# First pass of a sorted mixture-of-experts layer: rows gathered by one-hot products straight into transposed form, and the expert list made ahead of the rank selection

## The chip, the cores and the metric

The kernel is one program on 1 core of a Trainium2 chip (one NeuronCore with its engines TensorE, VectorE, ScalarE, GpSimd and SyncE, and 16 DMA engines). The metric is the time of one execution on the device in microseconds, the median over runs. In the rows PE is TensorE's matmul, PEld its weight load, DVE is VectorE, ACT ScalarE, POOL GpSimd, and SPq SyncE's queue of issued transfers.

## The reference, cut to what matters

Two decoder layers over 512 tokens of width 1024. Layer 0 has a state-space and a gated recurrent mixer, layer 1 has latent attention; each is followed by a mixture of experts, which the change touches:

```python
def hierarchical_moe(h, w_group, b_group, w_expert, b_expert, w1, w3, w2):
    g_logits = hf @ w_group + b_group                  # 8 groups
    g_sel = argmax(g_logits)                           # top-1 group
    e_logits = (hf @ w_expert + b_expert).reshape(n_tok, 8, 8)
    top_vals, top_idx = top_k(e_logits of that group, 2)
    gates = p_g[:, None] * softmax(top_vals)
    expert_id = g_sel * 8 + top_idx                    # 64 experts
    # tokens sorted by expert, padded; then for each expert
    y = (silu(xb @ w1[e]) * (xb @ w3[e])) @ w2[e]      # 1024 -> 256 -> 1024
    out[token] += gate * y
```

Everything is float32. The three matrices of one expert are 1 MiB each, and all 64 experts of both layers are read: this is most of the 447.84 MB that the page counts for all queues.

## The kernel before, in words

The instructions of each engine are written out by hand, in one order per engine, and engines meet on semaphores. Every engine works its list strictly in the written order, so a wait holds back all that stands behind it on that engine.

A mixture layer is done in NP = 19 passes. A pass takes one block of 128 rows: two strips of 64 rows or four strips of 32 rows, each strip with an expert of its own. Pass 0 is always the experts 0 and 1, whose strips are known before routing; of the other experts only those of index below 6 have fixed places. From turn 6 on, which expert is loaded when depends on the routing: VectorE works out the place (`turn_of`) of each expert by its token count, turns it into the list `elist`, and SyncE reads this list by `value_load` before it issues the weight loads. A pass on TensorE is: `te_rows` (8 transposes that bring the block's 128 x 1024 rows, `xin`, into the form `xtr` with the width on the partitions), `te_up` (w1 and w3), `te_hidden` (2 transposes), `te_down` (w2), and `te_combine` (one-hot products that add the result to the rows of x). The weights lie in 7 slots for w1 and w3 (`ring`, `wbuf`, `extra`, `region_a`) and 6 for w2; a slot is loaded again when `s_up` or `s_dn` says that the pass that used it is over. SyncE issues the loads in a fixed order, each behind its wait.

The rows of passes 1 to 18 are gathered by GpSimd with an indirect DMA from `hrow` in HBM, by the indices `blkidx`. Pass 0 doesn't wait for that. Before routing is complete its rows are gathered on TensorE: VectorE makes one-hot matrices `oh0[:, c, :]` (token of chunk c by slot of the block) from the ranks of the experts 0 and 1 (line 1390), and 8 products at line 1331 (4 chunks c by 2 halves of the width, 128 x 512 each) make the block with rows on the partitions. ScalarE copies it from PSUM to `xin[0]` (line 1511), `te_rows` transposes it (line 1554), and ScalarE copies the two halves to `xtr` (lines 1649 and 1653). `te_up` begins when the first half is there. On TensorE's list the order is: ranks (lines 1319 and 1321), counts (1325), products (1331), the list as a row (1335, waits for `s_ec`), transposes (1554), `te_up` (1569), tables (`places_tensor`, line 1341, waits for `s_hot`), `te_hidden`, `te_down`.

On VectorE the order behind the one-hots is: rank selection `of_choice(rk8, ...)`, counts, `turns`, `expert_list` (its last instruction, line 1457, signals `s_ec`), `of_choice(code8, ...)`, the copy of the list to `elist` (line 1424, waits for TensorE's 1335 by `s_er`, and signals SyncE by `s_el`), gates, and the destinations up to the one-hots `hot_s` (line 1440, signals `s_hot`). From TensorE's tables come `blkidx` (line 1462) and, with them, GpSimd's first gather for pass 1 (line 1534).

Of the kernel before, what the change touches and what calls it, by code (L numbers as in the profile page):

```python
# [9 lines left out]
ACT = mybir.ActivationFunctionType  # L10
AX = mybir.AxisListType

P = 128
D = 1024
T = 512
TC = T // P
# [81 lines left out]
def hybrid_decoder(nc, a, out):  # L98
    ctx = ExitStack()
    with ctx:  # L100
# [14 lines left out]
        extra = sb("extra", [P, 4096])  # L115
        smalls = sb("smalls", [P, 922])
        scr = sb("scr", [P, 2944])
# [14 lines left out]
        def small(n):  # L132
            s = smalls[:, spot[0]:spot[0] + n]
            spot[0] += n
            assert spot[0] <= 922
            return s
# [1129 lines left out]
        s_hst = sem("s_hst")  # L1266
        s_oh0, s_fr, s_fre = sem("s_oh0"), sem("s_fr"), sem("s_fre")
        s_hot, s_tab, s_dst = sem("s_hot"), sem("s_tab"), sem("s_dst")
# [23 lines left out]
        def route_tensor(l):  # L1292
# [34 lines left out]

            for nh in range(2):
                for c in range(TC):
                    TE.wait_ge(s_oh0, TC * l + c + 1)  # L1330
                    last = TE.matmul(ps[:, 2 + nh, :], oh0[:, c, :], h[:, c, nh * 512:(nh + 1) * 512],
                                     start=c == 0, stop=c == TC - 1)
                last.then_inc(s_fr, 1)
            TE.wait_ge(s_ec, l + 1)
# [28 lines left out]
        def route_vector(l):  # L1363
# [29 lines left out]

            of_choice(rk8, rk.rearrange("p c (g e) -> p c g e", g=NG))
            V.wait_ge(s_rc, 2 * l + 2)
            vlink(V.tensor_copy(cnts, ps[:, 5, 0:NE]))
            turns(l)
            expert_list(l)
            places(l)

        def turns(l):

            late, row, two = (con[:, i:i + NE] for i in (C_LATE, C_ROW, C_WIDE))
            stt(e1, cnts, CAP + 0.5, late, ALU.is_gt, ALU.mult)
# [5 lines left out]
            tt(e3, e3, e1, ALU.subtract)  # L1410
            tt(turn_of, e3, tcount[:, 0:NE], ALU.add)
            stt(wide, turn_of, STATIC + HEAVY - 0.5, two, ALU.is_lt, ALU.mult)
            ts(e1, turn_of, float(STATIC + HEAVY), ALU.min, 32.0, ALU.mult)
# [6 lines left out]
        def places(l):  # L1420

            of_choice(code8, by_expert(e1))
            V.wait_ge(s_er, l + 1)
            V.tensor_copy(elist[:, :], ps[0:1, 7, 0:NE]).then_inc(s_el, 1)
            gates(l)
# [79 lines left out]
        def route_scalar(l):  # L1505
            S.wait_ge(s_gu, l + 1)
            S.activation(t8e, t8, ACT.Exp).then_inc(s_re, 1)
            S.activation(v1, vd, ACT.Exp).then_inc(s_re, 1)
            for nh in range(2):
                S.wait_ge(s_fr, 2 * l + nh + 1)  # L1510
                S.activation(xin[0][:, nh * 512:(nh + 1) * 512], ps[:, 2 + nh, :], ACT.Copy).then_inc(s_fre, 1)

# [32 lines left out]
        def te_rows(n):  # L1545

            l, q = n // NP, n % NP
            if q:
                TE.wait_ge(s_xi[q % 2], 16 * (NP // 2 * l + (q + 1) // 2))
                TE.wait_ge(s_xte, 2 * n)  # L1550
            else:
                TE.wait_ge(s_fre, 2 * l + 2)
            for k in range(KC):
                last = TE.transpose(ps[:, k // 4, (k % 4) * ROWS:(k % 4 + 1) * ROWS], xin_block(q % 2, k), ident)  # L1554
                if k % 4 == 3:
                    last.then_inc(s_xtp, 1)
# [64 lines left out]
        def moe_tensor(l):  # L1621
            te_rows(NP * l)
            for q in range(NP):
# [155 lines left out]
        def moe_sync(l):  # L1779
# [3 lines left out]
            for q in range(NP):  # L1783
# [7 lines left out]
                for t, e in todo:  # L1791
                    if t == 6:
                        SP.wait_ge(s_fr, 2 * l + 2)
                        SP.wait_ge(s_hst, 64 * l + 64)
                    else:
                        SP.wait_ge(s_up, NP * l + PASS_AT[up_before(t)] + 1)
# [356 lines left out]
```

## Time and profile before

| | us |
|---|---|
| median of 3 runs | 1486.84 (1486.44 to 1490.22) |
| the profiled execution's own time | 1481.65 |
| its span | 1479.8 |
| PE busy | 1248.4 (84%) |
| DVE busy | 626.1 (42%) |
| ACT busy | 255.4 (17%) |
| mean DMA rate | 303 GB/s |
| mean granted clock of TensorE | 0.936 |

The span is the profiled stretch of that one execution; what lies around it is 1481.65 - 1479.8 = 1.85 us. The first mixture layer stands from about 215 to 717 us of the span and the second from about 971 to 1478 us. Busy shares are means over stages with different limits; the prediction reads the stages by themselves. The granted clock has two levels, 1.00 (2.4 GHz) and half of it (1.2 GHz); a number between is the mean over a stretch.

### The profile page before, as it was taken

Reading aid. Unit: us, or ns where it says so; the run is one execution under the profiler, and the core shown is the slowest. Engines: PE = TensorE matmul, PEld = TensorE weight load, DVE = VectorE, ACT = ScalarE, POOL = GpSimd, SP = SyncE. Lnnn points to the kernel's source line nnn. Section 1 sums busy time; section 2 is a strip of 40 time slices with the busy share of each in tenths; the row PEclk is TensorE's granted clock in tenths of the full one; section 3 lists DMA queues with packets and bytes.
Section 4 is the critical chain, followed back from the end, with each engine's and each line's share of the span. In section 5 each row is a group of like instructions: output and inputs, shape, how many; then the busy total and the mean of one; then the engine's idle time right before and its main releaser. Section 6 shows DMA issues by size and latency. Waiting matters only on the chain.

```text
span 1479.8 us, 16884 instructions
## 1 busy us (share of the span) xinstructions
PE 1248.4 (84%) x6452; PEld 577.3 (39%) x6452; DVE 626.1 (42%) x1212; ACT 255.4 (17%) x508; POOL 79.8 (5%) x81
## 2 busy tenths in 40 slices
PE   6989998996975965968899889999996777877777
PEld 5556454332322322323464556463332222222232
DVE  7998125633332322423415584155533233232233
ACT  5246111000000000000335553111000000000000
POOL 2014001000000000000000000001000000000000
PEclk9999999999898997988999999999998988988989
DMA  6101938899999999999410305358999999999996
GB/s 226 57 2 39 398 125 310 341 420 419 421 420 420 421 420 420 420 405 387 169 57 1 128 1 240 129 199 302 392 420 421 419 421 421 419 420 420 418 395 242
DMA packets 78131, 447.84 MB, mean 303 GB/s; under 512 B 10591, under 2 KB 12783, under 8 KB 29536
## 3 DMA queue, kind: packets, MB, share of 16 engines
q1 hardware_dynamic: 69536, 428.54, 71.1%
q0 software_dynamic: 6496, 11.84, 2.3%
q10 hardware_dynamic: 2016, 6.34, 1.1%
q8 instruction: 54, 0.88, 0.2%
q14 instruction: 29, 0.24, 0.0%
HBM read 451.06 MB, written 6.29 MB: 309 GB/s over the span
## 4 chain that ended last, share of the span: by engine, by line
PE 49%; DMA 34%; DVE 9%; SPq 4%; issue 2%; ACT 1%; DVEq 0%; POOLq 0%; ACTq 0%
DMA ring<-in_moe_w 20%; PE ps L1569 18%; DMA region_a<-in_moe_w 12%; PE ps L1606 4%; PE ps L463 4%; SPq L1761 3%; PE ps L906 3%; PE ps L1595 2%; PE ps L926 2%; PE ps L336 2%; PE ps L930 2%; PE ps L452 2%; PE ps L412 2%; DMA con<-in_p_const 1%; PE ps L980 1%
## 5 line engine op out<-in xcount | busy, mean ns | idle before, releaser
L1569 PE MATMUL ps<-ring,region_b 128*32 128x512 f32 (+1 forms) x1216 | 308.4, 671 | 98.1 <-DMA ring<-in_moe_w 58.9
L1606 PE MATMUL ps<-region_b 128*128 128x512 f32 x576 | 256.8, 599 | 1.4 <-ACT region_b L1666 1.4
L1684 DVE TENSOR_TENSOR x<-ps,x 128x512 f32<-128x512 f32 x288 | 199.1, 691 | 53.5 <-PE ps L1606 50.1
L1695 DVE TENSOR_TENSOR scr<-scr,ps 128x256 f32<-128x256 f32 x38 | 16.0, 421 | 468.4 <-ACT scr L1659 468.4
L1569 PE MATMUL ps<-wbuf,region_b 128*32 128x512 f32 x288 | 151.6, 688 | 61.9 <-DMA ring<-in_moe_w 61.9
L1569 PEld LDWEIGHTS ps<-ring,region_b 128*32 128x32 f32 (+1 forms) x1216 | 81.7, 131 | 253.1 <-issue 250.5
L1606 PEld LDWEIGHTS ps<-region_b 128*128 128x128 f32 x576 | 106.7, 190 | 151.8 <-issue 148.3
L1569 PE MATMUL ps<-extra,region_b 128*32 128x512 f32 x288 | 151.7, 688 | 0.0
L1595 PE MATMUL ps<-ring,scr 128*32 128x512 f32 (+1 forms) x704 | 132.6, 602 | 15.1 <-DVE scr L1701 15.1
L1569 PE MATMUL ps<-region_a,region_b 128*32 128x512 f32 x256 | 137.5, 700 | 0.0
L1659 ACT ACTIVATE scr<-ps 128x256 f32<-128x256 f32 x38 | 14.6, 383 | 458.2 <-PE ps L1569 458.2
L1569 PEld LDWEIGHTS ps<-wbuf,region_b 128*32 128x32 f32 x288 | 34.3, 125 | 122.1 <-issue 122.1
L1595 PE MATMUL ps<-wbuf,scr 128*32 128x512 f32 (+1 forms) x320 | 72.6, 596 | 7.1 <-DVE scr L1701 7.1
L1653 ACT ACTIVATE region_b<-ps 128x512 f32<-128x512 f32 x38 | 22.7, 597 | 260.4 <-PE ps L1554 260.4
L1595 PEld LDWEIGHTS ps<-ring,scr 128*32 128x32 f32 (+1 forms) x704 | 33.8, 117 | 67.2 <-issue 46.8
L1708 DVE COPY region_b<-ps 128x512 f32<-128x512 f32 x38 | 26.3, 692 | 78.7 <-PE ps L1595 78.7
L336 PE MATMUL ps<-region_b,wbuf 128*128 128x512 f32 x128 | 55.8, 594 | 0.0
L1666 ACT ACTIVATE region_b<-ps 128x512 f32<-128x512 f32 x38 | 22.7, 597 | 156.8 <-PE ps L1595 156.8
L471 DVE TENSOR_TENSOR x<-ps,x 128x512 f32<-128x512 f32 x16 | 11.1, 692 | 90.8 <-PE ps L463 46.3
L1534 POOL DMA_INDIRECT scr<-hrow,blkidx x18 | 18.1, 1005 | 441.9 <-PE ps L1554 376.3
L1534 POOL DMA_INDIRECT region_b<-hrow,blkidx x18 | 18.0, 1000 | 338.4 <-PE ps L1554 337.8
L336 PEld LDWEIGHTS ps<-region_b,wbuf 128*128 128x128 f32 x128 | 24.1, 190 | 30.0 <-issue 29.9
(319 smaller groups left out, 1589.8 us busy)
## 6 DMA issues: line engine op xcount, KB each, us to landing
ring<-in_moe_w SPq DMA_DIRECT2D x232, 1024.0 KB, 22.0
wbuf<-in_moe_w SPq DMA_DIRECT2D x76, 1024.0 KB, 22.7
extra<-in_moe_w SPq DMA_DIRECT2D x36, 1024.0 KB, 20.9
region_a<-in_moe_w SPq DMA_DIRECT2D x32, 1024.0 KB, 23.3
ring<-in_moe_w SPq DMA_DIRECT2D x16, 512.0 KB, 9.8
wbuf<-in_ev_w_in SPq DMA_DIRECT2D x3, 2048.0 KB, 15.3
wbuf<-in_ev_w_out SPq DMA_DIRECT2D x2, 2048.0 KB, 14.8
hrow<-region_a ACTq DMA_DIRECT2D x8, 512.0 KB, 10.4
```

The costliest lines, as they stand in the source:

```text
L336: last = TE.matmul(ps[:, bank, :], w[:, k, m * P:(m + 1) * P], hT[:, k, :], start=k == 0, stop=k == KC - 1)
L412: TE.matmul(ps[:, 4 + (n + 2) % 4, :], gT[:, k, (n // 2) * P:(n // 2 + 1) * P], wout0[n % 2][:, MT + k, :], start=k == 0, stop=False)
L452: last = TE.matmul(ps[:, 4 + (n + 2) % 4, :], ya[:, k, (n // 2) * P:(n // 2 + 1) * P], wout0[n % 2][:, k, :], start=False, stop=k == MT - 1)
L463: last = TE.matmul(ps[:, 4 + (n + 2) % 4, :], lhs(k, n // 2), wout[n % 2][:, k, :], start=k == 0, stop=k == KC - 1)
L906: last = TE.matmul(ps[:, 4 * n + c, 0:HW], hT[:, k, c * P:(c + 1) * P], win[n][:, k, :], start=k == 0, stop=k == KC - 1)
L926: last = TE.matmul(bank, cT[:, k, cc], wuq[:, k, n * 512:(n + 1) * 512], start=k == 0, stop=k == 2)
L1534: G.indirect_dma_start(xin[q % 2], None, hrow[l], bass.IndirectOffsetOnAxis(ap=blkidx[:, b:b + 1], axis=0), bounds_check=T - 1, oob_is_err ...
L1569: last = TE.matmul(ps[r, 2, :], xtr[:, k, r], up_weights(UP_SLOT[t], k), start=k == 0, stop=k == KC - 1)
L1595: last = TE.matmul(ps[r, 6 + nh, :], hidT[:, f, r], w2[t % SLOTS][:, at:at + 512], start=f == 0, stop=f == FC - 1)
L1606: TE.matmul(ps[:, SUMS[i % 4], :], back[:, i // 2, :], yo[:, (i % 2) * 512:(i % 2 + 1) * 512], start=True, stop=True).then_inc(s_cb, 1)
L1684: V.tensor_tensor(xs, ps[:, SUMS[i % 4], :], xs, ALU.add).then_inc(s_ca, 1)
L1761: nc.sync.dma_start(w13[b][:, n, :], src).then_inc(s, 16)
```

## The change

The products at line 1331 exchange their operands. Before, the one-hot matrix was held in the array and 512 columns of h were streamed, which gives rows on the partitions. Now a 128 x 128 block of h is held and the one-hot's 128 columns are streamed, which gives the transposed block at once: 8 blocks k of the width by 4 chunks c, 32 products of 128 x 128, written to the PSUM banks 0 and 1 where the transposes wrote before. The 8 products, ScalarE's two copies of line 1511 and the 8 transposes of pass 0 go. VectorE's counts, the first part of `turns` and `expert_list` move ahead of the rank selection; the rest of `turns` is a function of its own, `slots`; and the copy to `elist` moves ahead of `of_choice(code8, ...)`. The tile `smalls` grows from 922 to 936 columns, none of which is used.

```diff
-            for nh in range(2):
+            for k in range(KC):
                 for c in range(TC):
-                    TE.wait_ge(s_oh0, TC * l + c + 1)
-                    last = TE.matmul(ps[:, 2 + nh, :], oh0[:, c, :], h[:, c, nh * 512:(nh + 1) * 512],
-                                     start=c == 0, stop=c == TC - 1)
-                last.then_inc(s_fr, 1)
+                    if k == 0:
+                        TE.wait_ge(s_oh0, TC * l + c + 1)
+                    last = TE.matmul(ps[:, k // 4, (k % 4) * ROWS:(k % 4 + 1) * ROWS], h_block(c, k), oh0[:, c, :],
+                                     start=k % 4 == 0 and c == 0, stop=k % 4 == 3 and c == TC - 1)
+                if k % 4 == 3:
+                    last.then_inc(s_xtp, 1)
             TE.wait_ge(s_ec, l + 1)
             TE.matmul(ps[0:1, 7, 0:NE], ecol[0:NE, :], ident[0:NE, 0:NE], start=True, stop=True).then_inc(s_er, 1)
...
-            of_choice(rk8, rk.rearrange("p c (g e) -> p c g e", g=NG))
             V.wait_ge(s_rc, 2 * l + 2)
             vlink(V.tensor_copy(cnts, ps[:, 5, 0:NE]))
             turns(l)
             expert_list(l)
+            slots(l)
+            of_choice(rk8, rk.rearrange("p c (g e) -> p c g e", g=NG))
+            V.wait_ge(s_er, l + 1)
+            V.tensor_copy(elist[:, :], ps[0:1, 7, 0:NE]).then_inc(s_el, 1)
             places(l)
...
             tt(turn_of, e3, tcount[:, 0:NE], ALU.add)
+
+        def slots(l):
+
+            row, two = (con[:, i:i + NE] for i in (C_ROW, C_WIDE))
             stt(wide, turn_of, STATIC + HEAVY - 0.5, two, ALU.is_lt, ALU.mult)
...
             of_choice(code8, by_expert(e1))
-            V.wait_ge(s_er, l + 1)
-            V.tensor_copy(elist[:, :], ps[0:1, 7, 0:NE]).then_inc(s_el, 1)
             gates(l)
...
             S.activation(v1, vd, ACT.Exp).then_inc(s_re, 1)
-            for nh in range(2):
-                S.wait_ge(s_fr, 2 * l + nh + 1)
-                S.activation(xin[0][:, nh * 512:(nh + 1) * 512], ps[:, 2 + nh, :], ACT.Copy).then_inc(s_fre, 1)
...
         def moe_tensor(l):
-            te_rows(NP * l)
...
                     if t == 6:
-                        SP.wait_ge(s_fr, 2 * l + 2)
+                        SP.wait_ge(s_xtp, 2 * NP * l + 2)
                         SP.wait_ge(s_hst, 64 * l + 64)
```

On TensorE, between the counts (L1325) and the tables (L1341), the list before reads (ps is PSUM, region_a holds h, region_b the one-hots and `xtr`):

```order
L1325 MATMUL ps<-scr,con 128x64 x4
L1331 MATMUL ps<-region_a,region_b 128x512 [waits s_oh0] x8
L1335 MATMUL ps<-con,smalls 1x64 [waits s_ec]
L1554 MATMUL ps<-con,region_b 128x128 [waits s_fre]
L1554 MATMUL ps<-con,region_b 128x128 x7
L1569 MATMUL ps<-ring,region_b 64x512 [waits s_w131,s_w130,s_xte]
```

The same place with the change, where lines have moved by one or two (L1332 for L1331, L1337 for L1335, L1570 for L1569, L1343 for L1341):

```order
L1325 MATMUL ps<-scr,con 128x64 x4
L1332 MATMUL ps<-region_b,region_a 128x128 [waits s_oh0] x4
L1332 MATMUL ps<-region_b,region_a 128x128 x28
L1337 MATMUL ps<-con,smalls 1x64 [waits s_ec]
L1570 MATMUL ps<-ring,region_b 64x512 [waits s_w131,s_w130,s_xte]
L1570 MATMUL ps<-ring,region_b 64x512 x7
```

The transposes are gone, 8 wide products are 32 narrow ones, and the list's product still stands behind all of them. The first four, one for each chunk, each wait for their own one-hot.

On VectorE, the place where `turns` ended, with the rows of `expert_list` (64x64 and 64x1) now in the middle of it:

```order
 L570 TENSOR_TENSOR scr<-scr,con 128x64 [waits s_v]
-L579 SCALAR_TENSOR_TENSOR scr<-scr,con 128x64 [waits s_v]
+L574 TENSOR_SCALAR scr<-scr,con 64x64 [waits s_v]
+L570 TENSOR_TENSOR scr<-scr,con 64x64 [waits s_v]
+L1464 TENSOR_REDUCE smalls<-scr 64x1 [waits s_v]
+L579 SCALAR_TENSOR_TENSOR scr<-scr,con 128x64
```

What moved is `expert_list`, ahead of the seven instructions of `slots` (and, with the counts, ahead of the rank selection). A little further on, VectorE's list up to the copy of the list (`elist`) and to `of_choice(code8, ...)`, which begins with the last row:

```order
 L579 SCALAR_TENSOR_TENSOR scr<-scr 128x64 [waits s_v]
-L574 TENSOR_SCALAR scr<-scr,con 64x64 [waits s_v]
-L570 TENSOR_TENSOR scr<-scr,con 64x64 [waits s_v]
-L1457 TENSOR_REDUCE smalls<-scr 64x1 [waits s_v]
+L570 TENSOR_TENSOR scr<-ps,scr 128x256 [waits s_v]
+L1358 TENSOR_REDUCE scr<-scr 128x32 [waits s_v]
+L570 TENSOR_TENSOR scr<-scr 128x64 [waits s_v]
+L1360 TENSOR_REDUCE smalls<-scr 128x8 [waits s_v]
+L1403 CAST elist<-ps 1x64 [waits s_er,s_v]
 L570 TENSOR_TENSOR scr<-scr 128x256
```

The rank selection (four rows) now stands last before the copy of the list, and the copy, which waits for TensorE, stands ahead of `of_choice(code8, ...)` and all that follows it, where it stood behind it.

## Rows read from the trace of the kernel before

**Rows 1.** The page, shares of the chain that ended last, by line
```profile
DMA ring<-in_moe_w 20%; PE ps L1569 18%; DMA region_a<-in_moe_w 12%; PE ps L1606 4%; PE ps L463 4%; SPq L1761 3%; PE ps L906 3%; PE ps L1595 2%; PE ps L926 2%; PE ps L336 2%; PE ps L930 2%; PE ps L452 2%; PE ps L412 2%; DMA con<-in_p_const 1%; PE ps L980 1%
```

**Rows 2.** The chain in order of time, 240 to 345: start us, us, what
```profile
242.42 0.27 PE ps L1335 x2
...
244.02 7.09 PE ps L1569 x32
...
254.33 5.16 DMA scr<-hrow,blkidx
...
277.25 3.65 PE ps L1595 x16
280.91 7.00 PE ps L1569 x64
...
327.40 13.15 DMA ring<-in_moe_w
```

**Rows 3.** Windows: stretch, us, busy of PE, PEld, DVE, ACT, POOL, clock, DMA share, GB/s
```profile
276.00:280.00 4.00, 3.41 (x20) 1.51 (x21) 1.96 (x5) 0.60 (x1) 1.00 (x1) 1.00 0.32 100
...
284.00:288.00 4.00, 4.00 (x41) 1.07 (x30) 1.98 (x6) 0.02 (x1) 0.00 (x0) 1.00 1.01 422
```

**Rows 4.** Timeline of SP's queue, layer 0: start us, us, what
```profile
245.77 0.83 SPq L1761 DMA_DIRECT2D region_a<-in_moe_w  x2
...
280.95 0.81 SPq L1766 DMA_DIRECT2D ring<-in_moe_w  x2
```

**Rows 5.** Timeline of DVE, layer 0: start us, us, what, idle before and its releaser
```profile
234.02 1.87 DVE L1390 TENSOR_SCALAR region_b<-con,smalls,scr 128x64 f32<-128x64 f32 x8
235.81 0.41 DVE L570 TENSOR_TENSOR scr<-ps,scr 128x256 f32<-128x256 f32 x1
...
237.41 0.22 DVE L1396 COPY scr<-ps 128x64 f32<-128x64 f32 x1
...
239.87 0.23 DVE L579 SCALAR_TENSOR_TENSOR scr<-scr,con 128x64 f32<-128x64 f32 x1
...
241.62 0.25 DVE L574 TENSOR_SCALAR scr<-scr,con 64x64 f32<-64x64 f32 x1
...
242.29 0.41 DVE L570 TENSOR_TENSOR scr<-scr 128x256 f32<-128x256 f32 x1
...
243.94 0.21 DVE L1424 CAST elist<-ps 1x64 int32<-1x64 f32 x1
...
248.40 1.23 DVE L1440 TENSOR_TENSOR region_b<-con,smalls 128x1024 f32<-128x1024 f32 x1
```

**Rows 6.** Timeline of PE, layer 0
```profile
234.61 7.13 PE L1331 MATMUL ps<-region_a,region_b 128*128 128x512 f32 x16
...
251.04 1.98 PE L1341 MATMUL ps<-region_b 128*128 128x38 f32 x16
```

**Rows 7.** Line 980, products of 128x128 with 128*128 weights: durations ns min/median/max
```profile
L980 PEld LDWEIGHTS ps<-extra,region_a x160: 190/192/334, 854.5 to 914.7; 128*128 128x128 f32 x160
L980 PE MATMUL ps<-extra,region_a x160: 274/276/422, 854.6 to 914.8; 128*128 128x128 f32 x160
```

**Rows 8.** Timeline of PE in the attention: two groups of line 980
```profile
882.07 1.50 PE L980 MATMUL ps<-extra,region_a 128*128 128x128 f32 x12
...
907.01 3.29 PE L980 MATMUL ps<-extra,region_a 128*128 128x128 f32 x16
```

**Rows 9.** Windows, columns as in rows 3
```profile
215.00:227.00 12.00, 11.87 (x100) 11.36 (x99) 4.82 (x8) 4.78 (x8) 4.66 (x8) 1.00 0.85 325
...
905.00:911.00 6.00, 4.45 (x26) 4.48 (x27) 1.88 (x6) 2.44 (x5) 0.00 (x0) 0.72 0.94 356
```

**Rows 10.** The chain in order of time, layer 1
```profile
1006.80 1.92 PE ps L1341 x16
1009.78 5.86 DMA scr<-hrow,blkidx
```

**Rows 11.** Timeline of PE, layer 1: `te_down` of pass 0
```profile
1009.51 5.35 PE L1595 MATMUL ps<-ring,scr 128*64 128x512 f32 x16 [0.52 <-DVE scr L1701]
```

More of the change, by code:

```diff
@@ L115, in hybrid_decoder @@
         extra = sb("extra", [P, 4096])
-        smalls = sb("smalls", [P, 922])
+        smalls = sb("smalls", [P, 936])
         scr = sb("scr", [P, 2944])
@@ L134, in small @@
             spot[0] += n
-            assert spot[0] <= 922
+            assert spot[0] <= 936
             return s
@@ L1266, in hybrid_decoder @@
         s_hst = sem("s_hst")
-        s_oh0, s_fr, s_fre = sem("s_oh0"), sem("s_fr"), sem("s_fre")
+        s_oh0 = sem("s_oh0")
         s_hot, s_tab, s_dst = sem("s_hot"), sem("s_tab"), sem("s_dst")
@@ L1398, in route_vector @@
             expert_list(l)
+            slots(l)
+            of_choice(rk8, rk.rearrange("p c (g e) -> p c g e", g=NG))
+            V.wait_ge(s_er, l + 1)
+            V.tensor_copy(elist[:, :], ps[0:1, 7, 0:NE]).then_inc(s_el, 1)
             places(l)
         def turns(l):
-            late, row, two = (con[:, i:i + NE] for i in (C_LATE, C_ROW, C_WIDE))
+            late = con[:, C_LATE:C_LATE + NE]
             stt(e1, cnts, CAP + 0.5, late, ALU.is_gt, ALU.mult)
@@ L1547, in te_rows @@
             l, q = n // NP, n % NP
[L1548 to L1552, printed above, removed]
+            TE.wait_ge(s_xi[q % 2], 16 * (NP // 2 * l + (q + 1) // 2))
+            TE.wait_ge(s_xte, 2 * n)
             for k in range(KC):
```

## The prediction

> **What bounds the kernel now.** I read the shares of the chain that ended last first [rows 1]: the waits for expert weights (`ring` and `region_a` from `in_moe_w`) are 32% of the span and `te_up` (L1569) 18%. So both mixture layers are limited by weights and products by turns, and the change works only in the routing ahead of the first pass. The question is what a microsecond won there is worth at the end of the layer. The chain in order of time [rows 2] answers it for layer 0: the product of the list L1335 at 242.42, `te_up` of pass 0 at 244.02, GpSimd's gather for pass 1 from 254.33 and 5.16 us long, `te_down` of pass 1 at 277.25, ending at 280.91. Then come passes bound by TensorE until 327.40, where the first wait for weights stands, 13.15 us. The windows [rows 3] show the transfers nearly idle at 276 to 280 (100 GB/s) and at full rate from 284 on (422 GB/s). Between them is the issue at 280.95 [rows 4], which had waited for `te_down` of pass 1. From there on the layer is bytes by rate. What is moved before that idle stretch ends doesn't count in bytes; what counts is when `te_down` of pass 1 ends, and that hangs by a stiff chain on the start of the first gather. An earlier start of turn 6's load (245.77 in [rows 4]) gains nothing by itself.
>
> **Products.** The last of the eight one-hots ends at 234.02 + 1.87 = 235.89 [rows 5]. Before, 16 passes of 512 columns (each float32 product shows as two) began at 234.61 and took 7.13 us [rows 6]. Now 64 passes of 128 columns with a weight load each. The trace has this very form in line 980: 192 ns for the weight load and 276 ns for the product, each from issue to end [rows 7], but 12 of them in 1.50 us [rows 8]. Less the 0.28 us of one to its end that is (1.50 - 0.28) / 11 = 0.111 us; I take 0.112. The first round, k = 0, is held by the one-hots, which VectorE makes in 0.23 us each, and chunk 3's may start at 235.89 + 0.05 = 235.94 (0.05 is my estimate for the signal, between nothing and the 0.13 by which L1335, at 242.42, followed VectorE's next instruction, at 242.29). Behind it are 2 + 56 passes: 235.94 + 58 x 0.112 = 242.44. So the streaming ends where the wide one ended; no time is won in it, and the gain has to come from what stood behind it.
>
> The Trainium skill says otherwise of such a stream: in "TensorE: Matmul & The Clock Gate", Part 3, a weight load overlaps products in flight only when its row group differs, and here all row groups are the same. By that rule a pass would cost twice, 0.224 us, and the products 58 x 0.112 = 6.5 us more. The rows of line 980 show a full load behind each product at the pitch of one alone, so here I go by the row.
>
> **The list on TensorE.** Before, L1335 stood idle until VectorE had the list, 242.42 [rows 2]. Now VectorE starts the counts at about 235.81, needs 239.87 - 237.41 = 2.46 us for counts and `turns` and 242.29 - 241.62 = 0.67 us for the list [rows 5]: ready at 238.94. It then waits 3.5 us for TensorE, as its product stands behind all 32. So L1335 goes at 242.44, the same instant, but now bound by products instead of VectorE.
>
> **What goes behind it.** Before, 244.02 - 242.42 = 1.60 us passed from L1335 to `te_up`: 0.20 for L1335, then transposes and the copy of the first half. Now the first half is complete after k = 3 and was copied long before; the transposes are gone. `te_up` starts at 242.44 + 0.20 = 242.64, 1.38 us earlier. The second half's copy (0.6 us) lies beside the first half of `te_up`. The two copies of L1511 that go were ScalarE's and lay beside products; nothing is counted for them. `te_up` of pass 0 takes from 244.02 to 251.04, 7.02 us [rows 2, 6], so TensorE would be at the tables (L1341) at 249.66.
>
> **What VectorE pays.** Its work up to the list's copy is the same sum as before less `of_choice(code8)`; it is free at 242.29 and waits for the list's product: 242.44 + 0.27 + 0.03 = 242.74, against 243.94 before [rows 5]. Queued behind this wait are now `of_choice(code8)` (243.94 - 242.29 = 1.65 us) and then all from the copy to the end of L1440, 248.40 + 1.23 - 243.94 = 5.69 us. `hot_s` is ready at 242.74 + 1.65 + 5.69 = 250.08, before 249.63. That is 0.45 us later, and it is what is late next: TensorE reaches the tables at 249.66 and waits for it until about 250.14. Before it got there at 251.04 [rows 6] with 1.4 us in hand. So the tables, `blkidx`, and the gather of pass 1 move by 0.90 us, not by 1.38.
>
> SyncE's queue: the list's copy is 1.20 earlier and so is turn 6's load, 245.77 to about 244.6; turn 7's waits for `te_up` of pass 0 and moves 1.38. The gather, 0.90 earlier, meets these loads slightly further on than before, so I leave its 5.16 us. Its bounds are the two gathers of the trace, 5.16 and 5.86 [rows 2, 10].
>
> **Sum.** 0.90 us in each layer, since layer 1 shows the same chain (tables 1006.80, gather 1009.78 [rows 10]): 1.8 us. Against the profiled execution: span 1479.8 + 1.85 around it = 1481.65, less 1.8 = 1479.85. That execution was 5.2 us below the median of the runs shown, so for a median I take 1486.84 - 1.8 = 1485.0. **The forecast is no change that can be measured**: 1.8 us is 0.12%, and about 0.3% (4.5 us) is what a measurement of this kernel tells from none. Bounds: no better than VectorE's 242.29 for the list, which puts `hot_s` at 249.63 and TensorE at 249.66, 1.38 us per layer, 2.8 in all. The other bound is the double pitch below. Two things may come on top: a lapse of TensorE's clock in the first passes, as in layer 1, where `te_down` of pass 0 took 5.35 us instead of some 3.65 [rows 11, 2]. There it was hidden behind the gather; on a pass without such cover it costs 1.7. And the stretch bound by weights can come out differently by an event here or there; between its two instances in this trace I reckon with 1 to 2 us.
>
> **Rival 1: the narrow products run at double pitch, slower.** Place: the 32 products, on which the list's copy and so `hot_s` now hang. In the attention 16 passes of the same form took 3.29 us at 907, 0.20 us each, in a stretch whose mean clock was 0.72; TensorE had been idle in it [rows 8, 9]. Price at 0.20: the products end at 235.94 + 58 x 0.20 = 247.54, the list's copy is at 247.84, `hot_s` at 255.18 and the tables at 255.24, 4.2 us later than 251.04, 8.4 in both layers: 1490.1 on the profiled execution, 1495.2 as a median, 0.57% slower. The point from which it decides: a slower pitch takes 58 times its excess, and the 0.90 is used up at 0.128 us. Against it: from 215 to 227 TensorE ran 100 narrow passes, transposes and products of 72 columns, at clock 1.00 [rows 9], and the pauses between the four one-hots are 0.2 us each.
>
> That is also the time which the skill's rule on weight loads would give: 0.224 us a pass, tables at 256.6, 5.6 us per layer, 1493 on the profiled execution.
>
> **Rival 2: the early list is worth its full time, faster.** If the layer were bytes by rate from turn 6's load on, 1.2 us per layer plus what the shorter chain saves twice over could add up, and with the gather landing sooner on emptier queues (up to 0.7, the two gathers' difference) 2 x (1.38 + 0.7) = 4.2 us: 1477.5, median 1482.6; with a lucky course of the weights' stretch it passes 4.5. Against it is the idle stretch at 276 [rows 3], which swallows bytes moved early.
>
> **Rival 3: nothing moves.** `hot_s` or the gather decides and comes no earlier: 1481.65, median 1486.8. It needs VectorE's chain from the copy on 0.9 us longer than its rows; I see no reason, but it is in the same class as the forecast.
>
> **How the numbers follow.** The forecast (gain of 0.5 to 2.8 us) 60%; nothing moves or a microsecond or two lost (with a clock lapse) 21%; rival 1 7%, of which the rule's share is 2; rival 2 or a luckier course, beyond 4.5 us, 12%. So faster by over 0.3% 0.12, within it 0.80, slower 0.08 (rival 1 and a little of the lapses). The range: the runs shown reach from 1486.44 to 1490.22 and the profiled one lies at 1481.65, so a median of few runs may sit anywhere there. From 1481 (rival 2 and low runs) to 1489 (nothing moves and high runs); rival 1 stays outside.
>
> **What would show it.** In the changed profile: L1332 as 64 passes within about 8.1 us of 234.6, clock 1.00; L1337 without a wait for VectorE, right behind them; no row for xin's transposes of pass 0; `te_up` some 0.2 us behind L1337; the copy to `elist` waiting for TensorE; the tables L1343 waiting about 0.5 us for `hot_s`; the gather 0.9 us earlier in relation to the one-hots in both layers; an idle stretch of the transfers before `te_down` of pass 1 ends as before. The prediction is wrong if a pass of L1332 takes more than 0.128 us, if TensorE doesn't wait at the tables, or if the layer's end doesn't follow the gather.

## The result and the profile after

The changed kernel takes 1496.68 us (median of 20 runs, 1491.6 to 1503.69) against 1486.24 (20 runs, 1481.56 to 1492.47): ratio 1.0075, 95% interval 1.0061 to 1.0088, so 0.75% slower. The forecast was 1485.0 and its range ended at 1489; it was wrong. The profiled execution took 1492.13 us with a span of 1490.3, against 1481.65 and 1479.8. The mean clock is 0.935, as good as before's 0.936.

The page of the changed kernel (the span; the queue that carries instructions; the shares of the chain that ended last):

```profile
span 1490.3 us, 17040 instructions
...
q8 instruction: 55, 0.90, 0.3%
...
DMA ring<-in_moe_w 19%; PE ps L1570 17%; DMA region_a<-in_moe_w 12%; PE ps L1607 5%; PE ps L463 4%; SPq L1761 3%; PE ps L1596 3%; PE ps L906 3%; PE ps L926 2%; PE ps L1332 2%; PE ps L336 2%; PE ps L930 2%; PE ps L412 2%; PE ps L452 2%; DMA con<-in_p_const 1%
```

And the same queue in the kernel before:

```profile
span 1479.8 us, 16884 instructions
...
q8 instruction: 54, 0.88, 0.2%
```

Against [rows 1] one line is new: the gathering products L1332, 2% of the span, 30 us in two layers, stand on the chain themselves. TensorE's timeline around the routing of layer 0 says where (start us, us, engine, line, operation, idle time before it and its releaser):

```profile
233.45 15.50 PE L1332 MATMUL ps<-region_b,region_a 128*128 128x128 f32 x64
248.88 0.27 PE L1337 MATMUL ps<-con,smalls 64*1 64x64 f32 x2
249.08 7.09 PE L1570 MATMUL ps<-ring,region_b 128*64 128x512 f32 x32
256.63 1.98 PE L1343 MATMUL ps<-region_b 128*128 128x38 f32 x16 [0.46 <-DVE region_b L1447]
...
259.42 5.35 PE L1596 MATMUL ps<-ring,scr 128*64 128x512 f32 x16 [0.52 <-DVE scr L1701]
264.70 1.16 PE L1555 MATMUL ps<-con,scr 128*128 128x128 f32 x8
```

The 64 narrow passes take 15.50 us, where the 16 wide ones took 7.13 [rows 6] and 8.1 were expected. Behind them the order is the predicted one: L1337 waits for nothing, `te_up` follows 0.20 us behind it, and TensorE waits 0.46 us at the tables for `hot_s`. VectorE's timeline shows the list's copy standing at the products:

```profile
232.86 1.87 DVE L1392 TENSOR_SCALAR region_b<-con,smalls,scr 128x64 f32<-128x64 f32 x8
...
249.27 0.21 DVE L1403 CAST elist<-ps 1x64 int32<-1x64 f32 x1 [8.18 <-PE ps L1337]
```

Was it the clock? The windows of that stretch (columns as in [rows 3]):

```profile
237.00:241.00 4.00, 4.00 (x19) 4.00 (x18) 3.55 (x15) 0.00 (x0) 0.00 (x0) 1.00 0.47 189
...
245.00:249.00 4.00, 4.00 (x19) 3.84 (x18) 0.00 (x0) 0.01 (x1) 0.00 (x0) 1.00 0.02 4
...
261.00:265.00 4.00, 4.00 (x16) 1.29 (x13) 0.69 (x1) 0.18 (x1) 1.04 (x2) 0.76 0.78 303
```

It was not: 1.00 (2.4 GHz) all through the products, with the transfers idle at the end. It fell only later, in `te_down` of pass 0 (last row). What is long is the weight load. Its durations (ns, min/median/max), against 192 in [rows 7]:

```profile
L1332 PEld LDWEIGHTS ps<-region_b,region_a x128: 313/335/336, 233.5 to 1010.0; 128*128 128x128 f32 x128
L1332 PE MATMUL ps<-region_b,region_a x128: 401/402/504, 233.5 to 1010.1; 128*128 128x128 f32 x128
```

That is 143 ns more per load. The load engine is busy for the whole stretch (4.00 of 4.00 us), but so is TensorE, and in experiment one both are too, with 37 loads in the 4 us from 237 to 241 instead of 18. The busy share doesn't say which of them sets the pace; experiment one does.

The prologue varies by a microsecond between profiles, so the comparison counts from the first one-hot (234.02 before, 232.86 after, layer 0):

| from the first one-hot, us | before | forecast | after |
|---|---|---|---|
| the list's product | 8.40 | 8.42 | 16.02 |
| `te_up` of pass 0 | 10.00 | 8.62 | 16.22 |
| the tables | 17.02 | 16.12 | 23.77 |
| GpSimd's gather of pass 1 | 20.31 | 19.41 | 27.07 |
| `te_down` of pass 1 ends | 46.89 | 45.99 | 53.21 |

So 6.8 us are lost at the gather and 6.3 at the end of `te_down`. The chain of the changed kernel shows them carried on (start us, us, what):

```profile
286.07 7.00 PE ps L1570 x64
...
717.64 4.50 PE ps L1619 x10
...
1047.49 7.00 PE ps L1570 x64
...
1478.13 7.08 PE ps L1619 x16
```

The pieces of the chain before that answer to the last of layer 0, to the `te_up` of layer 1 and to the last of all:

```profile
712.39 4.50 PE ps L1618 x10
...
1037.05 7.00 PE ps L1569 x64
...
1467.61 7.08 PE ps L1618 x16
```

286.07 stands where 280.91 stood [rows 2], 5.16 later: 6.32 less the 1.16 by which the prologue was earlier. 717.64 is 5.25 later than 712.39: nothing is given back in the 430 us between. At 1047.49 it is 10.44 and at the last group 10.52, which is the difference of the spans (10.5).

Layer 1, counted from its own first one-hot (989.70 before, 994.44 after), lost 6.75 us at the tables too, but 5.7 at the end of `te_down` of pass 1 (53.05 against 47.35), for there the kernel before had the slow `te_down` of pass 0 as well (5.35 us [rows 11], 5.18 after). The two layers lost 6.3 + 5.7 = 12.0 us; the first one-hot of layer 0 came 1.16 us earlier in this execution than in the one before, and that of layer 1 4.74 later where 5.25 was carried into it, 0.51 less. That leaves 10.3 of the 10.5.

### The profile page after: what moved, and what is told of

Read it like the earlier page. It is cut to its first block, busy times and chain, and to the rows that moved or that the text cites. A ratio compares the mean times of both kernels' runs of the same rounds, so it can differ in the third digit from the quotient of the medians.

```text
span 1490.3 us, 17040 instructions
## 1 busy us (share of the span) xinstructions
PE 1264.2 (85%) x6532; PEld 598.5 (40%) x6532; DVE 625.9 (42%) x1212; ACT 253.3 (17%) x504; POOL 79.9 (5%) x81
## 4 chain that ended last, share of the span: by engine, by line
PE 52%; DMA 32%; DVE 9%; SPq 4%; issue 2%; ACT 1%; DVEq 0%; ACTq 0%
DMA ring<-in_moe_w 19%; PE ps L1570 17%; DMA region_a<-in_moe_w 12%; PE ps L1607 5%; PE ps L463 4%; SPq L1761 3%; PE ps L1596 3%; PE ps L906 3%; PE ps L926 2%; PE ps L1332 2%; PE ps L336 2%; PE ps L930 2%; PE ps L412 2%; PE ps L452 2%; DMA con<-in_p_const 1%
## 5 line engine op out<-in xcount | busy, mean ns | idle before, releaser
L1570 PE MATMUL ps<-ring,region_b 128*32 128x512 f32 (+1 forms) x1216 | 309.5, 672 | 98.4 <-DMA ring<-in_moe_w 58.6
L1570 PE MATMUL ps<-wbuf,region_b 128*32 128x512 f32 x288 | 152.2, 690 | 60.1 <-DMA ring<-in_moe_w 60.1
L1570 PEld LDWEIGHTS ps<-ring,region_b 128*32 128x32 f32 (+1 forms) x1216 | 81.7, 130 | 255.9 <-issue 253.9
L1570 PE MATMUL ps<-extra,region_b 128*32 128x512 f32 x288 | 152.3, 690 | 0.0
L1570 PE MATMUL ps<-region_a,region_b 128*32 128x512 f32 x256 | 138.2, 702 | 0.0
L1570 PEld LDWEIGHTS ps<-wbuf,region_b 128*32 128x32 f32 x288 | 34.3, 125 | 118.6 <-issue 118.6
```

The costliest lines, as they stand in the source:

```text
L1570: last = TE.matmul(ps[r, 2, :], xtr[:, k, r], up_weights(UP_SLOT[t], k), start=k == 0, stop=k == KC - 1)
```

## The experiments

Ratios are against runs of the kernel before on the same chip. Kernels one to four ran once each; of them the rows are read, not the time. They leave out the right assignment of the columns of `h` to the blocks, so pass 0 computes something else and layer 1 may be routed otherwise.

**One: the same products with neighbouring columns.** In the changed kernel the held operand `h_block(c, k)` is every eighth column of a row of `h`, 32 bytes apart.

```
-  TE.matmul(ps[...], h_block(c, k), oh0[:, c, :], ...)
+  TE.matmul(ps[...], h[:, c, k * P:(k + 1) * P], oh0[:, c, :], ...)
```

> The changed kernel with one edit: the block of h that each of the 32 products holds in the array is 128 neighbouring columns of h instead of every 8th column. It leaves the right assignment of columns out, so pass 0 works on other columns and layer 1 may be routed otherwise; layer 0's timeline is what is read. Theory A (the stride of the held operand makes its load slow, 335 ns a load and 0.241 us a pass): the load falls to about 190 ns, a pass to 0.112 us, the 64 passes to some 7.3 to 8.1 us from 15.5, and the first gather of layer 0 comes 0.9 us earlier against the first one-hot than in the kernel before (there 254.33 - 234.02 = 20.3 us). Rival B (the narrow form itself is slow: 32 short products into quarters of two banks with a one-hot streamed): loads stay at 335 ns and the 64 passes at about 15.5 us. Rival C (the clock): excluded already if the clock is 1.00 here as it was.

```profile
L1332 PEld LDWEIGHTS ps<-region_b,region_a x128: 186/192/192, 234.2 to 998.3; 128*128 128x128 f32 x128
...
234.21 8.08 PE L1332 MATMUL ps<-region_b,region_a 128*128 128x128 f32 x64
...
249.97 1.98 PE L1343 MATMUL ps<-region_b 128*128 128x38 f32 x16 [0.47 <-DVE region_b L1447]
```

```profile
253.26 4.28 DMA scr<-hrow,blkidx
```

Durations, timeline and, from the chain, the first gather. Nothing differs but which columns are held and their spacing, and the load is 192 ns and the 64 passes 8.08 us. The one time is 1480.75 us, span 1478.8. From the first one-hot (233.62) the list's product is at 8.60, the tables at 16.35, the gather at 19.64: 0.67 us earlier than before, where the forecast said 0.90. So up to the gather the forecast's arithmetic holds to a quarter of a microsecond once its one wrong input is put right. Behind it the layer gained more than was forecast: the gather took 4.28 us instead of 5.16, and `te_down` of pass 1 ends 45.33 us behind the first one-hot instead of 46.89, 1.56 earlier (1.57 in layer 1). Why the gather was shorter no run shows.

**Two to four: where the load begins to cost.** The same product with held columns 2 (two), 4 (three) and 3 (four) apart.

```
+  h[:, c, k // 2 * 256:(k // 2 + 1) * 256].rearrange("p (q k) -> p k q", k=2)[:, k % 2, :]   # two
+  h[:, c, k % 6 // 3 * 384:(k % 6 // 3 + 1) * 384].rearrange("p (q k) -> p k q", k=3)[:, k % 3, :]   # four
```

The one with columns 4 apart is written likewise, over 512 columns with k=4.

> The changed kernel, held blocks taken with every 2nd column of 256 neighbouring ones instead of every 8th (columns otherwise assigned than in the reference; layer 0's timeline is read). Theory A: the load's duration lies between 190 ns and the 309 ns that the projection with stride 4 shows in the kernel before (L331). If the cost grows with the span of memory that one load crosses, it is nearer to 190; if any stride costs the same, it is at 309 or more. Rival B: 335 ns and 15.5 us as before.

> The changed kernel, held blocks with every 4th column of 512 (columns otherwise assigned; layer 0's timeline is read). Theory A: the load takes about 309 ns as in L331, which has this stride, and a pass 0.241 - 0.026 = 0.215 us, 64 of them 13.8 us. Rival B: 335 ns and 15.5 us.

> The changed kernel with blocks of h held that take every 3rd column of 384 (columns otherwise assigned than in the reference; layer 0's timeline is read). So far a load takes 192 ns at stride 1, 196 at 2, 329 at 4, 335 at 8. If the cost begins where neighbouring elements stop lying in the same 16 bytes, stride 3 (12 bytes) is in between, some 250 to 310 ns; if it begins as soon as a pair of elements spans more than 8 bytes, it is at 320 or more.

The load's durations in two, four and three, in the order of their spacing (2, 3, 4 columns):

```profile
L1332 PEld LDWEIGHTS ps<-region_b,region_a x128: 193/196/197, 234.7 to 997.8; 128*128 128x128 f32 x128
```

```profile
L1332 PEld LDWEIGHTS ps<-region_b,region_a x128: 251/261/265, 235.5 to 1003.9; 128*128 128x128 f32 x128
```

```profile
L1332 PEld LDWEIGHTS ps<-region_b,region_a x128: 308/329/332, 233.5 to 1009.4; 128*128 128x128 f32 x128
```

| held columns apart (bytes) | 1 (4) | 2 (8) | 3 (12) | 4 (16) | 8 (32) |
|---|---|---|---|---|---|
| load, ns | 192 | 196 | 261 | 329 | 335 |
| 64 passes, us | 8.08 | 8.44 | 11.71 | 15.20 | 15.50 |

With columns 4 apart, 309 ns and 13.8 us were expected from line 331; it came out at 329 ns and 15.20 us. The cost doesn't grow with the memory passed over (8 apart costs 6 ns more than 4 apart) but in a step: nearly nothing at 8 bytes (4 ns), all of it at 16, half of it at 12. In the Trainium skill, "SBUF — State Buffer", the section "Door 1: The DMA port swizzle", SBUF is said to have lines of 16 bytes, at full bandwidth with two or more accesses to a line and at a price for each crossing. These loads agree: 2 apart is two accesses to a line, 4 and 8 apart are one, and 3 apart lies between. The transposes' loads (last section) follow it in direction, at a smaller price.

**Five and six: paying for the layout elsewhere.** If `h` lies permuted in memory, so that a block's columns are neighbours, the products are quick. Five lets VectorE write `h` with a stride (512 bytes) as it makes it in line 218; six lets it read `x` and `gain` with one (32 bytes) and write neighbours. Here six:

```
-  V.scalar_tensor_tensor(h[:, c, :], x[:, c, :], rstd[:, c:c + 1], gain[:, :], ...)
+  V.scalar_tensor_tensor(h[:, c, :].rearrange("p (k q) -> p k q", k=KC), <x and gain: "p (q k) -> p k q">, ...)
-  hs = h[:, c, :].rearrange("p (q k) -> p k q", k=KC)     # and h_block, xin likewise
+  hs = h[:, c, :].rearrange("p (k q) -> p k q", k=KC)
```

> The changed kernel with h laid out in another order, complete in its computation: VectorE writes the normalised rows so that the 128 columns of one block k lie side by side (its output is strided by 128 instead), and the products, all transposes and the gathered rows use contiguous blocks. Theory A: products at 0.112 us a pass, about 8 us in all, and by my forecast's sum 0.90 us per layer under the kernel before: 0.998 to 1.0 of it (about 1484 to 1486 us), against 1.0075 for the changed kernel. If VectorE writes slower with a stride of 512 bytes, L218 shows more than 1.28 us and the norms lose that much up to four times each. Rival B: the products stay at 15.5 us and the ratio at 1.0075.

> The same other order of h as in e4_h_permuted, complete in its computation, but made by reading x and the gains with a stride of 8 columns and writing h contiguously. In e4 the write with a stride of 512 bytes took VectorE 2.00 us a chunk instead of 1.285, and that stood ahead of the transposes in every norm. Theory A2 (the strided write is dear, a strided read is not): L218 is back at about 1.3 us, the products stay at 192 ns a load and 8.1 us in all, and the first gather is 19.6 us behind the first one-hot as in e1_contiguous, against 20.3 before: 0.7 us a layer, a ratio of 0.998 to 1.000. Rival: the stride costs the same on the reading side, L218 at 2.0 us, and the ratio stays at 1.0016 as in e4.

Line 218 of before, of five and of six (durations ns):

```profile
L218 DVE SCALAR_TENSOR_TENSOR region_a<-x,smalls,gain x16: 1284/1285/1287, 9.3 to 973.5; 128x1024 f32<-128x1024 f32 x16
```

```profile
L218 DVE SCALAR_TENSOR_TENSOR region_a<-x,smalls,gain x16: 1985/2002/2047, 9.2 to 979.2; 128x1024 f32<-128x1024 f32 x16
```

```profile
L218 DVE SCALAR_TENSOR_TENSOR region_a<-x,smalls,gain x16: 2062/2081/2130, 9.3 to 982.8; 128x1024 f32<-128x1024 f32 x16
```

Both have loads of 192 ns, 64 passes in 8.08 and 8.07 us, and the gather 19.64 us behind the first one-hot, the 0.67 won. But each of the 16 norms costs 0.72 or 0.80 us more. Eight of them lie ahead of layer 0's routing and part of that is on the path: the first one-hot comes at 236.63 and 237.59 instead of 234.02. Five came to 1490.83, ratio 1.0016 (0.9999 to 1.0033); six to 1493.74, 1.0040 (1.0025 to 1.0055). That reading with a stride would be cheaper was my own theory, and it fell. The price moves from TensorE's load to VectorE, it doesn't go. How much of the two ratios is the norms' is not separated: both profiles also hold the stall of experiment ten (5.14 and 5.35 us).

**Seven and eight: the two halves of the change apart.** Seven has after's products with before's order on VectorE; eight has before's products with the list early.

```
seven, against after:   + of_choice(rk8, ...); slots first, expert_list(l) behind it
eight, against before:  + expert_list split: the list first, then slots(l), of_choice, then
                        + V.wait_ge(s_er, l + 1); V.tensor_copy(elist[:, :], ps[0:1, 7, 0:NE])
```

> One half of the change alone: the narrow products with their stride of 8 columns, with VectorE's order of the kernel before (rank selection first, list late, its copy behind the selection of the codes). If the whole loss is in the products, it is all here: 64 passes in 15.5 us, and `te_up` of pass 0 some 16.2 us behind the first one-hot, as in the changed kernel. The list's copy waits for TensorE here too, but the selection of the codes (1.65 us) lies ahead of it, so `hot_s` is ready before TensorE reaches the tables and these come 0.5 us earlier than in the changed kernel: ratio 1.0065 to 1.0075. If the order on VectorE were what costs, the ratio would be near 1.00 here.

> The other half alone: products, ScalarE's copies and transposes as in the kernel before, with VectorE's new order. The list is ready long before the products end, so L1335 goes right behind them, some 0.7 us earlier than before, and `te_up` of pass 0 and the tables with it (250.3 instead of 251.04 where the first one-hot is at 234.02). VectorE's copy no longer waits, `hot_s` stays where it was (249.63). 0.7 us a layer, ratio 0.998 to 1.000. If the loss of the changed kernel came from the order, this kernel would be at 1.005 or more.

Timeline of TensorE in seven:

```profile
233.92 15.50 PE L1332 MATMUL ps<-region_b,region_a 128*128 128x128 f32 x64
...
256.57 1.98 PE L1343 MATMUL ps<-region_b 128*128 128x38 f32 x16
...
264.99 1.93 PE L1555 MATMUL ps<-con,scr 128*128 128x128 f32 x8 [1.98 <-DMA scr<-hrow,blkidx]
267.61 9.26 PE L1570 MATMUL ps<-ring,region_b 128*64 128x512 f32 x32 [0.69 <-ACT region_b L1653]
```

The tables wait for nothing and come 23.24 us behind the first one-hot (233.33), 0.53 earlier than in the changed kernel. Median of 4 runs 1498.1, ratio 1.0072 (1.0053 to 1.0090): the products carry the whole loss as far as the times can tell, and the moved list, with products this slow, costs the half microsecond at the tables. The last two rows are taken up in experiment eleven.

Timeline of TensorE in eight, then its windows:

```profile
240.65 0.27 PE L1335 MATMUL ps<-con,smalls 64*1 64x64 f32 x2
241.40 1.16 PE L1559 MATMUL ps<-con,region_b 128*128 128x128 f32 x8 [0.49 <-ACT region_b L1516]
...
249.82 1.98 PE L1341 MATMUL ps<-region_b 128*128 128x38 f32 x16
...
258.84 1.82 PE L1559 MATMUL ps<-con,scr 128*128 128x128 f32 x8 [2.57 <-DMA scr<-hrow,blkidx]
261.35 9.36 PE L1574 MATMUL ps<-ring,region_b 128*64 128x512 f32 x32 [0.69 <-ACT region_b L1658]
```

```profile
259.00:262.00 3.00, 2.31 (x10) 1.56 (x12) 2.01 (x7) 0.60 (x1) 0.56 (x1) 0.52 0.98 350
262.00:265.00 3.00, 3.00 (x10) 0.89 (x8) 2.55 (x10) 0.00 (x0) 0.43 (x1) 0.50 1.00 421
```

The list's product comes 7.66 us behind the one-hots (232.99), 0.74 earlier than before. But the transposes behind it wait for ScalarE's copy of xin, and the tables gain only 0.19 us, where 0.7 was expected: another engine was as late as the one made earlier. The second thing to see is `te_up` of pass 1, 9.36 us instead of 7.09, at clock 0.50 (1.2 GHz), after TensorE stood 2.57 us waiting for the gather. Median 1484.73, ratio 0.9989 (0.9975 to 1.0004): no difference told apart.

**Nine: six, with the list's product between the fifth and sixth block.**

```
   for k in range(KC):
+      if k == 5: TE.wait_ge(s_ec, l + 1); TE.matmul(ps[0:1, 7, 0:NE], ecol[0:NE, :], ...)
```

> e5_read_strided with one more edit: TensorE's product of the list stands between the fifth and the sixth block of the products instead of behind the last. The list is ready about 4.9 us after the first one-hot, the sixth block begins about 5.6 us after it, so nothing waits; VectorE's copy of the list no longer waits for the last product. `hot_s` comes 0.75 us earlier than in e5 and the tables 0.5 us, the gather some 19.1 us behind the first one-hot: 1.2 us a layer against the kernel before, ratio 0.9975 to 0.9995. If the waits on VectorE were not what held the tables, it would be as e5.

The gather comes at 257.61, 19.31 behind the first one-hot (238.30), 0.33 earlier than in six (0.5 expected); TensorE no longer waits at the tables. Median 1494.2, ratio 1.0044 (1.0027 to 1.0062), where 0.9975 to 0.9995 was expected: that rested on norms as quick as before, and their price stays.

**Ten: does a longer program cost by itself?** The profiles of two to six and of nine hold a stall ahead of the last stretch, 4.01 to 5.35 us, that before's hasn't. The chain of five:

```profile
1459.33 5.14 issue
```

"issue" is a wait for nothing that the profile shows. Those kernels have 55 packets on the instruction queue, before has 54. Ten is the kernel before, with the products that only keep TensorE busy ahead of the routing cut, in both layers, into more, narrower ones of about the same columns (80 passes more, each with its load):

```
-  for _ in range(n): TE.matmul(ps[:, 7, :], ident, tcount, ...)
+  for _ in range(23): TE.matmul(ps[:, 7, 0:111], ident, tcount[:, 0:111], ...)
+  for _ in range(2): TE.matmul(ps[0:32, 7, 0:16], ident[:, 0:32], tcount[:, 0:16], ...)
```

> The kernel before, with the five wide matmuls of the clock keeper (line 1290) replaced by 23 narrow ones and two tiny ones in each layer: 80 more passes on TensorE, as many as the changed kernel has more, in a place where TensorE waits for VectorE anyway (1.15 us; the narrow ones take up to 1.1 us longer). In five of the kernels with that many instructions the last pass of layer 1 stood still for 4 to 5.4 us with its weights there, and ran at half clock behind it, some 7 us in all; in the kernels with the old number this wasn't seen. Theory S (the number of TensorE's instructions moves a fetch of instructions into that place): the page's instruction queue shows 55 packets, the profile or part of the timed runs have the stall, and the ratio lies at 1.001 to 1.005. Rival: the stalls come from something else in those kernels; ratio 0.999 to 1.001, no stall.

Its page and chain:

```profile
span 1485.9 us, 17044 instructions
...
q8 instruction: 55, 0.90, 0.2%
...
1454.28 4.27 issue
1458.55 9.57 PE ps L1571 x64
```

The stall is there with the work unchanged: 4.27 us, and then a slow `te_up` (9.57 against 7.11). But the profiles of the changed kernel, of one and of seven have 55 packets and no stall, and in the timed runs ten is not told from before: 1487.5, ratio 1.0010 (0.9990 to 1.0029). So it comes in some executions, and how often stays open. The loss of the change doesn't hang on it, since after's profile has none and shows all 10.5 us; whether it is why after's timed runs spread so far (1491.6 to 1503.69) was not settled.

**Eleven: fill the wait that the early list lengthens.** Eight, with three products into an unused bank while TensorE waits for the gather of pass 1:

```
+  for _ in range(3):
+      TE.matmul(ps[:, 4, :], ident, tcount, start=True, stop=True)
```

> e7_list_only with three matmuls of 512 columns added on TensorE behind `te_down` of pass 0 of each layer, where it waits 2 to 2.6 us for the first gather; they write a bank that nobody reads and change nothing in the result. In e7's profile the clock was at 0.50 from 259 to 265 behind this wait, and `te_up` of pass 1 took 9.36 us instead of 7.09, the transposes 1.82 instead of 1.16. Theory L (the lapse follows the wait): the clock stays 1.00, `te_up` of pass 1 is 7.09, and each layer gains up to 3 us where it lapsed: ratio to the kernel before 0.996 to 0.998, against 0.9989 for e7. Rival: the three matmuls end after the gather has landed and cost up to 0.5 us a layer, the clock lapses elsewhere; ratio 0.999 to 1.000.

Timeline of TensorE, then a window:

```profile
255.92 2.84 PE L1641 MATMUL ps<-con 128*128 128x512 f32 x6
258.78 1.16 PE L1559 MATMUL ps<-con,scr 128*128 128x128 f32 x8
260.63 7.09 PE L1574 MATMUL ps<-ring,region_b 128*64 128x512 f32 x32 [0.69 <-ACT region_b L1660]
```

```profile
260.00:265.00 5.00, 4.37 (x22) 1.51 (x24) 4.11 (x16) 0.58 (x1) 0.99 (x1) 1.00 0.99 383
```

The clock is 1.00 there, and `te_up` takes 7.09 us. Its median is 1482.3 (12 runs, 1478.93 to 1484.36) against 1485.45 (23 runs), ratio 0.9974 (0.9958 to 0.9990): 0.26% faster than the kernel before, and so faster than the changed one too. Eight's interval (0.9975 to 1.0004) overlaps it, so the times don't settle that the filling adds to the early list. Nor does the profile show where the gain over the kernel before comes from: `te_down` of pass 1 ends 47.43 us behind the first one-hot in layer 0 and 47.13 in layer 1, against 46.89 and 47.35 before.

The length of the wait doesn't decide alone either. Seven waited 1.98 us for the gather and had `te_up` at 9.26 us; ten waited 1.98 us and the kernel before 2.06, both with 7.09. And `te_down` of pass 0 in the changed kernel ran slow (5.35 us) behind a wait of 0.52.

## Why the prediction was wrong

- **Products (the step that failed).** The prediction took 0.112 us a pass from line 980. Measured: (16.02 - 1.92) / 58 = 0.243. Same dtype, same 128x128 form, but line 980 holds neighbouring columns and `h_block` every eighth. The row that would have shown it stood in the trace before, and was not read: a product in line 331 holds columns 4 apart.

```profile
L331 PEld LDWEIGHTS ps<-wbuf,region_b x64: 307/309/331, 18.6 to 45.4; 128*128 128x128 f32 x64
L331 PE MATMUL ps<-wbuf,region_b x64: 592/593/792, 18.6 to 45.9; 128*128 128x512 f32 x64
```

  Its 309 ns are hidden behind 512 streamed columns (593 ns); behind 128 columns nothing hides them. "The trace has this very form" looked at the tile's shape, not at how it is read.
- **The rest of the sum up to the gather, with that one term changed.** 235.94 + 58 x 0.243 = 250.0 for the end of the products, and by the same additions the tables 6.7 us later than before; measured 6.75. The bound of 0.128 us a pass, from which the change loses at the gather, fits the rows: with columns 2 apart, (8.96 - 1.92) / 58 = 0.121 us a pass, the gather comes 0.3 us earlier than before, with 3 apart, 0.178 us, 3.0 later. So does "a slower pitch takes 58 times its excess".
- **The list on TensorE, and what goes behind it.** Right in order: no wait for VectorE, `te_up` 0.20 us behind. Experiment one has the list's product at 8.60 where 8.42 was forecast.
- **What VectorE pays.** Right: 0.46 us of waiting at the tables, 0.47 in experiment one, and seven takes it away. The gain was 0.67 a layer instead of 0.90 there, mostly the 0.18 us by which the products end later.
- **The gather's length (a term that was mis-sized too).** The prediction left it at 5.16 us, with 5.16 and 5.86 for bounds. In layer 0 it took 4.28 us in experiment one and 4.08, 4.30 and 4.63 in five, six and nine, so with quick products a layer wins 1.6 us at the end of `te_down` and not 0.9. Both layers together would still have been 3.1 us, below the 4.5 that tell from no change.
- **What a microsecond at the gather is worth.** Right for the changed kernel: 6.8 us at the gather became 6.3 at the end of `te_down` and stayed to the end of the span. The missing half microsecond is a wait that went: TensorE of before stood 2.06 us for the gather at the transposes ahead of pass 1,

```profile
259.54 1.16 PE L1554 MATMUL ps<-con,scr 128*128 128x128 f32 x8 [2.06 <-DMA scr<-hrow,blkidx]
```

  and after doesn't, because `te_down` of pass 0 took 5.35 us instead of 3.65 in a stretch of clock 0.76, the lapse that the prediction named: 6.75 + 1.70 - 2.06 = 6.4.
- **Rival 1** named the right place and was given 7%. Its price, 0.20 us a pass, was below the measured 0.243, and both its causes were wrong. The clock was 1.00. In experiment one a pass with its load comes every (8.60 - 1.92) / 58 = 0.115 us, where the wide products took 7.13 / 64 = 0.111 us for each 128 columns with a quarter of the loads, so loads of 192 ns do run beside products on the same row group. By "TensorE: Matmul & The Clock Gate", Part 3, of the Trainium skill, a load overlaps products in flight when its row group differs, or when it goes into a background weight buffer; the prediction took the first condition alone, and these rows rule out that it is the only one. That its 5.6 us a layer and its 1493 us came near the measured 6.8 and 1492.13 is luck: another mechanism gave them.
- **Rival 2** (faster by 4 us or more) had one half right: with quick products the gather does land sooner, by 0.88 us in experiment one. But the tables come 0.67 earlier and not 1.38, so a layer wins 1.6 us instead of 2.1.
- **The chances.** 0.08 on slower rested on clock and row group. The question that was left out is whether the operation that lends its price reads its operands in the same pattern.

## What to carry to other kernels

A narrow product is as cheap as its weight load, so before 512-wide products are turned into 128-wide ones with the operands exchanged, look at the spacing of what will be held: here 8 bytes apart was nearly free and 16 doubled the pass. When a duration is borrowed from another line, match the access pattern as well as the shape, and look for lines where the same pattern is hidden behind something longer. When one engine's result is made earlier, name the engine that is next late, and what the longer wait does to TensorE's clock.

## What the runs showed of the hardware that was not expected

- A weight load of 128x128 float32 takes 192 ns with neighbouring columns, 196, 261, 329 and 335 ns at 2, 3, 4 and 8 apart. The transposes in line 231 also hold every eighth column of `h` and load at 196 ns at the median. They pay for the spacing too, only less: in five, with neighbouring columns, the same transposes (line 233 there) load in 141 ns. Before, then five:

```profile
L231 PEld LDWEIGHTS ps<-con,region_a x128: 185/196/227, 10.7 to 978.6; 128*128 128x128 f32 x128
```

```profile
L233 PEld LDWEIGHTS ps<-con,region_a x128: 138/141/231, 11.3 to 984.4; 128*128 128x128 f32 x128
```

  So the spacing costs a transpose's load 55 ns and a product's 143. Why it differs was not tried. A transpose shows as one pass and a float32 product as two.
- VectorE's product of three operands over 128x1024 float32 takes 1285 ns with neighbours, 2002 when it writes with a stride of 512 bytes, 2081 when it reads two operands with 32.
- With a wait of 2.57 us filled by three products, the clock was 1.00 in the pass behind it and 0.50 without them, in one profile of each: 7.09 against 9.36 us for the same 32 passes. Before, a wait of 2.06 us in the same place had no such fall (7.09 us); of two kernels that waited 1.98 us, seven had it (9.26 us) and ten had not (7.09 us).
- The first gather of layer 0 took from 4.08 us (five) to 5.68 us (eight); what decides it was not tried.
- 80 passes more, with about the same columns in all, went with one packet more on the instruction queue and a stall of 4.27 us in the profiled execution.
